# Second FFN's out stages: matmuls of 512 columns over both activation parts, and accumulators copied out before they are added

**Profiler page.** How to read it: one execution, slowest core, us unless ns; L and a number is a source line. 1 busy time by engine, 2 the same in 40 slices (tenths; PEclk the granted TensorE clock), 3 DMA queues, 4 the chain that set the end, 5 groups by cost and what they waited for, 6 DMA issues and landing times. The chain is left out here.

```text
span 2542.8 us, 39831 instructions
## 1 busy us (share of the span) xinstructions
PE 2418.9 (95%) x16288; PEld 2200.0 (87%) x16288; DVE 1728.5 (68%) x2035; ACT 1034.6 (41%) x1109; POOL 222.5 (9%) x250
## 2 busy tenths in 40 slices
PE   5899999999999998889999979989999999999998
PEld 3478799887899998889999979989788899888998
DVE  3357877778778779798777767657767455444554
ACT  3233343333443454444444433433434344434443
POOL 2500413132133000000000000000000000000000
PEclk8899999999999999999999989999999999999999
DMA  9967777878877865454566658567678556655652
GB/s 332 360 244 275 267 272 259 302 256 297 273 263 269 308 233 166 158 190 167 166 209 215 213 177 281 181 212 269 233 248 308 185 183 199 194 187 176 195 176 99
DMA packets 296990, 584.58 MB, mean 230 GB/s; under 512 B 10324, under 2 KB 35412, under 8 KB 295316
## 3 DMA queue, kind: packets, MB, share of 16 engines
q1 hardware_dynamic: 291408, 559.98, 64.6%
q0 software_dynamic: 4144, 22.28, 2.5%
q10 hardware_dynamic: 1300, 0.35, 0.1%
HBM read 569.98 MB, written 12.58 MB: 229 GB/s over the span
## 5 line engine op out<-in xcount | busy, mean ns | idle before, releaser
L900 DVE TENSOR_TENSOR wlo<-raw,whi 128x1024 fp32r<-128x1024 f32 x800 | 984.6, 1272 | 591.4 <-ACT whi L524 580.2
L524 ACT ACTIVATE whi<-raw 128x1024 fp32r<-128x1024 f32 x800 | 803.6, 1052 | 1237.1 <-PE gps L296 1185.3
L296 PE MATMUL gps<-whi,hs 128*128 128x512 f32 (+1 forms) x2816 | 874.9, 389 | 25.1 <-DVE wlo L900 18.0
L296 PE MATMUL gps<-hs,whi 128*128 128x256 f32 x3584 | 662.9, 287 | 36.6 <-DVE hs L1448 14.9
L296 PEld LDWEIGHTS gps<-whi,hs 128*128 128x128 f32 x2816 | 532.0, 190 | 134.5 <-DVE wlo L900 22.4
L296 PEld LDWEIGHTS gps<-hs,whi 128*128 128x128 f32 x3584 | 564.2, 194 | 49.2 <-issue 29.0
L296 PE MATMUL gps<-wlo,hs 128*128 128x512 f32 (+1 forms) x1408 | 545.0, 387 | 0.0
L296 PE MATMUL gps<-hs,wlo 128*128 128x256 f32 x1792 | 509.8, 284 | 0.0
L296 PE MATMUL gps<-ffs,whi 128*128 128x256 f32 x2752 | 498.9, 284 | 5.3 <-DVE wlo L900 5.3
L296 PEld LDWEIGHTS gps<-ffs,whi 128*128 128x128 f32 x2752 | 429.1, 192 | 7.3 <-DVE wlo L900 6.9
L296 PE MATMUL gps<-ffs,wlo 128*128 128x256 f32 x1376 | 389.3, 283 | 0.0
(11 more groups left out here) (251 smaller groups left out, 1231.6 us busy)
## 6 DMA issues: line engine op xcount, KB each, us to landing
raw<-in_w_ffn_in_dram SPq DMA_DIRECT2D x160, 1024.0 KB
raw<-in_w_ada_dram SPq DMA_DIRECT2D x112, 1024.0 KB
raw<-in_w_in_dram SPq DMA_DIRECT2D x80, 1024.0 KB
raw<-in_w_ffn_out_dram SPq DMA_DIRECT2D x56, 1024.0 KB
pre<-in_w_ada_dram SPq DMA_DIRECT2D x32, 1024.0 KB, 13.8
raw<-in_w_ffn_out_dram SPq DMA_DIRECT2D x40, 768.0 KB
raw<-in_w_a_proj_dram SPq DMA_DIRECT2D x16, 1024.0 KB
raw<-in_w_b_glu_dram SPq DMA_DIRECT2D x32, 512.0 KB
```

The costliest lines, as they stand in the source:

```text
L296: return pe.matmul(out, lhsT, rhs, start=start, stop=stop, skip_group_check=True)
L524: act.activation(whi[:, mpos % SPLIT, h, :], raw[:, pos % RING, h, :], ACT.Copy).then_inc(hi_ready, 1)
L900: ins = dve.tensor_tensor(wlo[:, mpos % SPLIT, h, :], raw[:, pos % RING, h, :], whi[:, mpos % SPLIT, h, :].bitcast(F32), ALU.subtract)
```

**Starting point.**

| what | value |
| --- | --- |
| time, median of 3 runs | 2543.23 us (2542.69 to 2544.08) |
| the profiled execution's own time | 2544.55 us |
| its span in the profile | 2542.8 us |
| TensorE matmul busy | 2418.9 us (95%) |
| VectorE busy | 1728.5 us (68%) |
| ScalarE busy | 1034.6 us (41%) |
| DMA read from HBM | 569.98 MB |
| mean duration of a matmul of 256 columns on `ffs` | 284 ns high part, 283 ns low part |
| mean duration of a matmul of 512 columns on `hs` | 389 ns high part, 387 ns low part |
| ScalarE activation of 128x1024 from `gps` (line 620) | 1006 ns |
| VectorE gated add of 128x256 from `gps` (line 1006) | 475 ns |
| last VectorE gated add starts / span ends | 2531.72 us (two adds, 0.88 us) / 2542.8 us |

**Reference program.**

```python
D_MODEL, SEQ, D_FF = 2048, 256, 5504

def swiglu(h, w_in, w_out):
    a, b = jnp.split(h @ w_in, 2, axis=-1)
    return (jax.nn.silu(a) * b) @ w_out

    # first FFN and mixer
    ...
    h = modulate(x, norm_ffn2[l], sh3, sc3)
    x = x + 0.5 * g3 * swiglu(h, w_ffn2_in[l], w_ffn2_out[l])
    return rms_norm(x, norm_final)
```

**Change tried.** It concerns the phases whose results go into the residual with gate 2, which are the out stages of the second FFN. `ffs` holds the high and the low half of an activation tile side by side, so one matmul of 512 columns multiplies a high weight tile by both; the low weight tile is multiplied by the high half in a matmul of 256 columns, as before. An output tile now fills a whole bank, the left half with high by high and low by high, the right half with high by low. A group of four output tiles takes all four banks of `gps`, with no second set. ScalarE copies the banks to `kept` in SBUF (tiles 0 and 1 in one copy, then 2, then 3), and VectorE adds each tile's two halves to `xT` from there; the last group alone is added straight from PSUM. The copies and adds are placed between the splits of the next group's first slabs, and the loops over these bodies are unrolled.

```diff
+        wps = gps[:, :, :, :].rearrange("p b (h w) s -> p (b h) (w s)", w=2)
+        kept = [half, at("kept1", W, [P, 2, COLS])]
...
+                def slab_wide(g, i, s, mp, k0):
+                    for j in range(4):
+                        if s == 0 and j % 2 == 0:
+                            pe.wait_ge(psum_free(j // 2), r.q + 2 * i + g)
+                        for k in range(ph.chunks[s]):
+                            hi = whi[:, mp % SPLIT, k, P * j:P * j + P]
+                            lo = wlo[:, mp % SPLIT, k, P * j:P * j + P]
+                            both = moving[:, k0 + k, :, :].rearrange("p w s -> p (w s)")
+                            mm(pe, wps[:, j, :], hi, both, k0 + k == 0, False)
+                            ins = mm(pe, wps[:, j, 0:S], lo, moving[:, k0 + k, 0, :], False,
+                                     k0 + k == sum(ph.chunks) - 1)
+                        yield ins
...
+                    elif ph.wide:
+                        n = 2 * i + g
+                        if r.t + n:
+                            act.wait_ge(sem("x_added"), r.t + n)
+                        act.wait_ge(sem("tiles_done"), 2 * (r.t + n) + 1)
+                        act.activation(kept[0][:, :, :], wps[:, 0:2, :], ACT.Copy).then_inc(psum_free(0), 1)
+                        act.wait_ge(sem("tiles_done"), 2 * (r.t + n) + 2)
+                        act.activation(kept[1][:, 0, :], wps[:, 2, :], ACT.Copy)
+                        act.wait_ge(slab_done, m_end)
+                        act.activation(kept[1][:, 1, :], wps[:, 3, :], ACT.Copy).then_inc(psum_free(1), 1)
...
+            def gated_add(ph, t, src):
+                gate, xt = hg[:, ph.gate, :], xT[:, t, :]
+                return dve.scalar_tensor_tensor(out=xt, in0=src, scalar=gate[:, t:t + 1], in1=xt,
+                                                op0=ALU.mult, op1=ALU.add)
...
+            def add_kept(ph, n, h):
+
+                dve.wait_ge(psum_free(h), r.q + n + 1)
+                for part in range(2):
+                    for j in range(2):
+                        ins = gated_add(ph, 4 * n + 2 * h + j, kept[h][:, j, S * part:S * part + S])
+                    if part == 0:
+                        link(ins)
+                if h:
+                    ins.then_inc(sem("x_added"), 1)
+                    if ph.norm == 3:
+                        dve.wait_ge(sem("x_added"), r.t + n + 1)
+                        gains(ph, n)
...
+            def add_last(ph, m_end):
+
+                for j in range(4):
+                    if j == 0:
+                        dve.wait_ge(sem("tiles_done"), 2 * (r.t + 3) + 1)
+                    elif j == 2:
+                        dve.wait_ge(sem("tiles_done"), 2 * (r.t + 3) + 2)
+                    elif j == 3:
+                        dve.wait_ge(slab_done, m_end)
+                    link(gated_add(ph, 12 + j, wps[:, j, 0:S]))
+                    gated_add(ph, 12 + j, wps[:, j, S:2 * S]).then_inc(sem("x_new") if j < 3 else psum_free(1), 1)
+                dve.wait_ge(sem("x_new"), 9)
+                dve.wait_ge(psum_free(1), r.q + 4)
+                gains(ph, 3)
```

More of the change, by code:

```diff
@@ L85, in __init__ @@
         assert len(self.stream) % RING == 0 and n % SPLIT == 0
+        self.wide = evac == "resid" and gate == 2
+        self.rounds = (2 if self.wide else 1) * bodies
 def plan():
@@ L127, in __init__ @@
     def __init__(self):
-        self.n = self.m = self.q = self.c = self.p = self.pt = 0
+        self.n = self.m = self.q = self.c = self.p = self.pt = self.t = 0
 def build(nc, a):
@@ L563, in first_slab, with first_two @@
                 hi(n0 // RING, s, m0 + s, s)
-            def first_two(ph, i=None, side=iter(())):
+            def first_two(ph, i=None, side=iter(()), between=None):
                 n0, m0 = starts[id(ph)]
@@ L569, in first_two @@
                 for s in range(2):
+                    if s == 1 and between is not None:
+                        between()
                     if i is None:
@@ L582, in squares @@
             def squares(ph, n, q):
-                act.wait_ge(psum_free(n % 2), q)
+                if ph.wide:
+                    act.wait_ge(sem("x_added"), r.t + n + 1)
+                else:
+                    act.wait_ge(psum_free(n % 2), q)
                 act.activation(sq[:, :, :], xT[:, 4 * n:4 * n + 4, :], ACT.Square, scale=D ** -0.5
@@ L610, in evacuate @@
                     if ph.norm is not None and 2 * i + g == 3:
-                        last_squares(ph, q)
+                        last_squares(ph, r.q + 4 if ph.wide else q)
+                    elif ph.wide:
[8 more added lines that the diff above has]
+                        act.activation(kept[1][:, 1, :], wps[:, 3, :], ACT.Copy).then_inc(psum_free(1), 1)
                     return
@@ L663, in gemm @@
                 per, mper = len(ph.stream), 2 * ph.slabs
+                if ph.evac == "pair" and r.t:
+                    act.wait_ge(sem("x_added"), r.t)
                 def body(i, nxt):
@@ L676, in body @@
                                 next(side, None)
+                        between = None
+                        if ph.wide:
+                            between = lambda: evacuate(ph, i, 1, m0 + i * mper + 2 * ph.slabs, 0)
                         if g == 0:
@@ L679, in body @@
                                 if what == "w" and gg == 1 and s < 2:
+                                    if ph.wide and s == 1:
+                                        evacuate(ph, i, 0, m0 + i * mper + ph.slabs, 0)
                                     mp = ph.slabs + s
@@ L683, in body @@
                         elif nxt == "loop":
-                            first_two(ph, i, side)
+                            first_two(ph, i, side, between)
                         elif nxt is not None and ph.norm is not None:
@@ L687, in body @@
                         elif nxt is not None:
-                            first_two(nxt, side=side)
+                            first_two(nxt, side=side, between=between)
                         if g == 1:
@@ L692, in body @@
                                     pass
-                        evacuate(ph, i, g, m0 + i * mper + (g + 1) * ph.slabs, r.q + i + 1)
-                if ph.bodies > 1 and not ph.side and ph.norm is None:
+                        if not ph.wide or ph.norm is not None and 2 * i + g == 3:
+                            evacuate(ph, i, g, m0 + i * mper + (g + 1) * ph.slabs, r.q + i + 1)
+                if ph.bodies > 1 and not ph.side and ph.norm is None and not ph.wide:
                     if after_norm:
@@ L703, in gemm @@
                 body(ph.bodies - 1, following)
-                r.q += ph.bodies
+                r.q += ph.rounds
+                if ph.wide:
+                    r.t += 2 * ph.bodies
                 r.p += {"pair": ph.bodies, "glu": 2 * ph.bodies}.get(ph.evac, 0)
@@ L951, in first_two @@
                     if s == 1 and between is not None:
-                        multiply(*between)
+                        between()
                     if i is None:
@@ L965, in multiply, with gains @@
                                   ).then_inc(psum_free(1), 1)
+            def gated_add(ph, t, src):
+                gate, xt = hg[:, ph.gate, :], xT[:, t, :]
+                return dve.scalar_tensor_tensor(out=xt, in0=src, scalar=gate[:, t:t + 1], in1=xt,
+                                                op0=ALU.mult, op1=ALU.add)
+            def gains(ph, n):
+                for j in range(4):
+                    t = 4 * n + j
+                    ins = dve.tensor_scalar(xg[:, t, :], xT[:, t, :], N_FIN[:, t:t + 1], None, ALU.mult)
+                ins.then_inc(sem("x_gained"), 1)
+            def add_kept(ph, n, h):
[23 more added lines that the diff above has]
+                gains(ph, 3)
             owed_taps = []
@@ L1010, in evacuate @@
                     ins.then_inc(psum_free(b), 1)
[L1011 to L1018, removed]
                 elif ph.evac == "conv":
@@ L1066, in body @@
                                 mp = gg * ph.slabs + s
+                                if ph.wide and gg == 1 and s == 1:
+                                    add_kept(ph, 2 * i, 0)
                                 if not (after_norm and isinstance(i, int) and i == 0 and gg == 0):
@@ L1071, in body @@
                                 next(side, None)
+                                if ph.wide and gg == 1 and s == 1:
+                                    add_kept(ph, 2 * i, 1)
                         if g == 1:
-                            between = (ph, m0 + i * mper + 2 * ph.slabs, r.q + i + 1) if ph.evac == "pair" else None
+                            m_end, between = m0 + i * mper + 2 * ph.slabs, None
+                            if ph.evac == "pair":
+                                between = lambda: multiply(ph, m_end, r.q + i + 1)
+                            elif ph.wide:
```

(22 more changed lines are left out.)

**Effect.** Change in run time: -0.28%.

| | before | changed |
| --- | --- | --- |
| time, median | 2544.08 us (9 runs, 2542.24 to 2545.88) | 2536.74 us (9 runs, 2535.3 to 2538.74) |
| ratio to before | | 0.9972, 95% interval 0.9962 to 0.9982 |
| span of the profiled execution | 2542.8 us | 2535.0 us |

The account below looks back on a forecast made before the run. TensorE's unbroken stream of matmuls was taken as the bound. Saved starts were to gain 7 to 9 us, less 0.5 us allowed for side costs, giving 2536.2 us, range 2531.5 to 2540.0.

Parts of the forecast that it names:

- the term: Second FFN's out stages: one matmul start saved per pair, 0.010 to 0.013 us times 688 pairs, 7 to 9 us gained.
- Group boundaries: Out stages, next group's first tile waiting for a bank copy: 2.1 us left for a copy of about 1 us.
- The strongest way to the other side: Eight group boundaries: ScalarE's copies held behind the split cost some 2 us each, about 2552 us; chance of slower 0.05.
- The tail: End of the kernel after the last slab: claimed to stay at about two adds.
- all side costs: Out stages: added copies, doubled adds and waits for copies at group ends, allowed 0.5 us together.

**Why the prediction was right, and where it was off.**

The forecast was 2536.2 us, 7.0 us below the 2543.23 us then known for the kernel before. Measured were 2536.74 us, a gain of 7.3 us, and a gain of 6.2 us when both kernels ran again. The path and the kind of gain were right; that the number came so close is in part luck, since one stage gave half of the term, the end lost more than was said, and the two gains measured differ by 1.1 us.

**The cause: one matmul start in three saved.** The forecast took TensorE's unbroken stream as the bound and priced the merge from the distance between starts, not from the matmuls' durations. That is what happened. When the high weights' 512-column matmuls were split back into two of 256 columns, with every copy, add, bank and wait of the change left in place, the kernel took 2544.86 us, level with the kernel before (ratio 1.0004, 0.9995 to 1.0014), while the changed kernel beside it took 2537.42 us. Each matmul comes with its own weight load, so a load was saved with each start; no run separates the two.

**The price of a start.** In this kernel's traces a matmul of 256 columns takes 0.120 us from start to start, one of 384 columns 0.173 us (0.52 us for three, in the stage just ahead of the last out stage), one of 512 columns 0.227 us (0.68 us for three), at a granted clock of 1.00, the 2.4 GHz level. Taking the columns off at 2.4 GHz (0.1067, 0.160, 0.2133 us) leaves 0.0133 us each time. Saved once for each of 688 pairs this would be 9.2 us. The Trainium skill (TensorE: Matmul & The Clock Gate, section Back-to-back issue gap) gives N / 2.4 + 2.5 ns for a matmul on its own. By that rule the estimated gain would be 688 times 2.5 ns, 1.7 us; the traces here, where each matmul brings its own weights, don't agree, and the measurement decides.

**The size of the term: right in the sum, not in each stage.** The forecast took 0.010 to 0.013 us per pair for both stages, 7 to 9 us. The last stage gave the full start, 0.0130 us for 368 pairs, 4.8 us. The first gave 0.0067 us for 320 pairs, 2.1 us, in the changed kernel and again in its repeat. Together that is 6.9 us. In the first stage the steps repeat as 0.346, 0.358 and 0.356 us, so one pair in three gives the full start and the others next to none. Running all wide matmuls of a tile ahead of its narrow ones brought both stages to about 0.350 us a pair and the time to 2538.11 us, no better; what sets the first stage's step was not found.

**Group boundaries cost nothing, as forecast.** The strongest way to the other side was that ScalarE's copies, held behind the weight split, would stop TensorE at each of the eight boundaries and bring 2552 us. In the trace the copy of tiles 0 and 1 ended at 2487.80 us, about 1 us before the group's last matmul was done (2488.8 us), and TensorE kept its step across the boundary. So it did at all the others: in both out stages no two neighbouring matmuls on `ffs` start more than 0.245 us apart, except at eight places right behind small matmuls on other tensors, which are there in the kernel before too and cost about 0.08 us each in both. The added work did land in idle time: over the last out stage VectorE is busy for 71.1 us, against 65.3 us before, and ScalarE for 61.2 us, against 55.5 us, of 136.1 and 140.9 us.

**The tail was mis-sized.** The forecast said that the end would stay at about two adds after the last slab. In its place VectorE does eight linked adds of about 0.47 us in a row, 3.74 us, more than TensorE needs for the last tiles, so the last add ends 2.0 us after the last matmul's start instead of 1.2 us. From that start to the end of the span it is 11.98 us, against 11.44 us: 0.5 us lost. The 0.5 us that was allowed for all side costs just covered it, though it was meant for the boundaries too. The stage steps less the tail give 6.4 us; the two comparisons measured 7.3 and 6.2 us. The two profiled executions lie 7.8 us apart, but 1.6 us of that is there before the first out stage begins, in code that the change leaves alone, and is scatter between executions.

**What to carry to other kernels.**

Where TensorE's stream has no gaps, price a merge of matmuls by the distance between starts, narrow against wide, in the same trace; the duration of one matmul (284 against 389 ns here) overlaps its neighbours and would have promised 179 ns a pair, over ten times as much. Two products with the same weights whose moving operands lie side by side can be one matmul, if the wider result's way out of PSUM fits under the last slab and the next one. Check the end of the last stage by itself: work doubled off the critical path is on it there.

**What the runs showed of the hardware.**

- In streams of one width, each matmul with its own weights, a matmul's step was its columns at 2.4 GHz plus 0.0133 us at 256, 384 and 512 columns. With four matmuls of 128 columns in place of one of 512, the step was 0.113 us instead of the 0.067 us that this rule gives, and the kernel took 2711.97 us. The weight loads started evenly, one every 0.113 us, and the matmuls unevenly, which fits loads that pace the stream; in the kernel before, matmuls of 1 and of 64 columns stepped at 0.112 us too. The Trainium skill (TensorE: Matmul & The Clock Gate, section LDWEIGHTS) gives P / 1.2 for a load of P columns, an estimate of 107 ns for 128 columns; the measured 113 ns lies 6 ns above it.
- With those short matmuls the granted clock of the last stage was 0.74 to 0.89 over windows of 40 us in which TensorE was busy for every one of the 40 us. It fell to 0.50, the 1.2 GHz level, three times, each time 1 to 3 us after a burst of matmuls of 1 column had begun; at that level the step per pair was 1.067 us, that is 0.213 us a matmul, against 0.113 us. In the first out stage, with the same short matmuls and no such bursts, it stayed at 1.00 for 180 us. Three of the same bursts among matmuls of 256 columns, in the kernel before, left it at 1.00 from 2400 to 2531 us as well. This is one execution, and no run tells what part the short matmuls and what part the bursts have in it.
- The same two instructions in turn, 512 and 256 columns, stepped at 0.3533 us in one stage and at 0.3467 us in another, in both profiles of the kernel. No run here shows why.
